# Splitting the first norm's 32 modulation blocks between TensorE (20) and VectorE (12) in a streaming encoder step

## The chip, the cores and the metric

The kernel runs on one core of one Trainium2 chip. The metric is the device time of one execution in microseconds (us). All arithmetic is in float32. The engines are named as in the profile: PE (TensorE; PEld is its weight loads), DVE (VectorE), ACT (ScalarE), POOL (GpSimd) and SP (SyncE, which here only issues the loads of the weight stream).

## The reference

One layer of an encoder for 512 prompt tokens and 32 sample tokens, each group with its own condition vector `c`. Only the head of it matters here:

```python
mod = jax.nn.silu(c) @ w_ada + b_ada          # (2, 6 * 2048)
shift1, scale1, gate1, shift2, scale2, gate2 = jnp.split(mod, N_MOD, axis=-1)
h = rms_norm(x) * (1 + scale1) + shift1       # shift and scale of a token's own group
proj = h @ w_in                               # everything else hangs on h
```

`shift1` and `scale1` are 2 x 2048 columns of `mod`, that is 32 blocks of 128 columns for each of the two condition vectors. After them come attention in two forms, a merge, and a mixture of 16384 single-neuron experts.

## The kernel before

**The weight stream.** All weights lie in memory as blocks of 128 x 2048 floats (1 MB), `wstream`, in an order that the list `SEQ` gives. SP loads position n of `SEQ` into slot n % 4 of the tile `ring` as soon as that slot's semaphore `w_used` says that the block four positions earlier has been used. SP works through the list in order: a position whose slot is still in use holds back all later ones.

**The first norm's blocks** are positions 0 to 31 of the stream. All 32 are "row" blocks: PE multiplies the condition vectors `cT` (after SiLU, 128 x 2 at a time) with a block in 16 matmuls (`ada_row`), which gives a row of 2 x 128 in PSUM. ACT copies four such rows to SBUF (`copy_rows`, in `rows_trip`), PE turns them into columns (`ada_cols`), and DVE adds the bias and writes them to `mod` (`mod_out`). Four blocks make a trip, and there are eight trips, six in a first part and two in a second (`A_PARTS`).

**Another way to do a block** stands in the kernel already, for the modulation blocks of the later stages: `mod_block`. There the block is stored transposed (`ada_t`), and DVE multiplies it with the condition rows `crow` (both vectors, each copied to all 128 partitions) and sums along the rows. That takes four products of 512 columns for the first vector, one of 2048 for the second, and two short instructions.

**Beside the blocks**, in the same stretch: ACT issues the loads of `x_t` in four pieces, one (two loads, 512 and 576 KB) after each of its first four trips. DVE squares the pieces (`squares(0)` to `squares(3)`), sums the squares over the channels (L1291), and signals `sq_ok`. PE adds up over the partitions (`sumsq`), DVE and ACT make the reciprocal root from that (`norm`, `root`), and DVE multiplies x with it (`scaled`, 32 instructions). In the kernel before, PE runs `sumsq` after six trips, and `norm` and `scaled` run while PE does the last two. After the last trip DVE makes the factors `cf` (`coefs`), and only then ACT applies factor and shift channel block by channel block (ACT's `norm`), PE following it with the first projection.

**The condition rows** `crow` are loaded by ACT after its fifth trip (2 MB, one row copied to 128 partitions), and ACT takes their SiLU after its `norm`.

Each engine runs its list in order, and an instruction that waits holds back everything behind it on that engine.

Of the kernel before, what the change touches and what calls it, by code (L numbers as in the profile page):

```python
# [6 lines left out]
D, TP, TS, PAST = 2048, 512, 32, 128  # L7
T = TP + TS
P = 128
KC = D // P  # L10
# [5 lines left out]
CG = (0, 2 * P, T)  # L16
# [8 lines left out]
RING = 4  # L25
# [7 lines left out]
ADA_A = 2 * KC  # L33
# [16 lines left out]

GT = ((0, 1), (2, 3, 4))
KT = ((0, 1), (0, 1, 2, 3, 4, 5))
SEQ, AT, UNIT = list(range(ADA_A)), {}, {}


def place(g, kind, j, b):
    AT[g, kind, j] = len(SEQ)
    SEQ.append(b)


def unit(*key):
# [85 lines left out]
def build(nc, wstream, x_t, c_t, c_rows, b_ada, g1, g2, kvg, final_g, fbias, lat_cache, kr_cache, kf_cache, vf_cache,  # L147
          logf_cache, keys, peer_u, peer_v, aug_ones, consts, outs):
    F32, U32 = mybir.dt.float32, mybir.dt.uint32
    ACT, ALU, AX = mybir.ActivationFunctionType, mybir.AluOpType, mybir.AxisListType  # L150
# [8 lines left out]
    with ExitStack() as ctx:  # L159
# [7 lines left out]
        ring = sb("ring", [P, RING, D])  # L167
        first = sb("first", [P, GR * D])
        hg = [first[:, 0:2 * D].rearrange("p (k t) -> p k t", k=KC), sb("h_last", [P, KC, WG[1]])]
# [33 lines left out]
        late = sb("late", [P, 3 * D])  # L203
# [53 lines left out]
        cT = sb("cT", [P, KC, 2])  # L257
# [3 lines left out]
        mod = sb("mod", [P, N_MOD, 2])  # L261
        cf = sb("cf", [P, KC, 2])
        rstd = sb("rstd", [P, T])
# [22 lines left out]
        pb = [quads[i // 4][:, (i % 4) * 512:(i % 4 + 1) * 512] for i in range(8)]  # L286


        w_in = [sem(f"w_in{r}") for r in range(RING)]
        w_used = [sem(f"w_used{r}") for r in range(RING)]  # L290
        small_in = sem("small_in")
        c_in, cst_in, bada_in = sem("c_in"), sem("cst_in"), sem("bada_in")
# [47 lines left out]
        block = ctx.enter_context(nc.Block())  # L340

        NSMALL = 7
        A_PARTS = ((0, ADA_A // 4 - 2), (ADA_A // 4 - 2, ADA_A // 4))

        def later(i):

# [46 lines left out]
        def _(pe):  # L393
            def mm(out, lhsT, rhs, start=True, stop=True):
                return nc.tensor.matmul(out, lhsT, rhs, start=start, stop=stop)  # L395
# [2 lines left out]
                p = in_.shape[0]  # L398
                return nc.tensor.transpose(out, in_, ident[0:p, 0:p])  # L399

            def blk(base, j, i=0, per=4):

                b = base + j
                pe.wait_ge(w_in[b % RING], 16 * (b // RING + 1) + 16 * (per // RING) * i)
                return b % RING

            def used(ins, slot):
                ins.then_inc(w_used[slot], 1)

            def ada_row(base, j, i, ps):  # L410

                s = blk(base, j, i)
                for k in range(KC):
                    last = mm(ps, cT[:, k, :], ring[:, s, k * P:(k + 1) * P], k == 0, k == KC - 1)
                last.then_inc(ada_ok, 1)
                pe.drain().then_inc(w_used[s], 1)

            def ada_cols(n, blocks, batch, ps):

                pe.wait_ge(row_ok, blocks)  # L420
                pe.wait_ge(col_ok, batch)
                for j in range(n):
                    last = mm(ps[:, 2 * j:2 * j + 2], mrow[:, j, :], ident[0:2, 0:2])
                last.then_inc(col_ps, 1)

            def sumsq():

                for hf in range(2):
                    mm(pb[hf][:, 0:WG[hf]], cn["ones"], rstd[:, CG[hf]:CG[hf + 1]]).then_inc(ssq_ok, 1)


            pe.wait_ge(silu_ok, 1)
            for t0, t1 in A_PARTS:
                with pe.Fori(t0, t1) as i:
                    for j in range(4):
                        ada_row(0, j, i, pb[2 + j][0:2, 0:P])
                    pe.wait_ge(cst_in, 16)
                    ada_cols(4, 4 * i + 4, i + 1, pb[6])
                if t0 == 0:
                    pe.wait_ge(sq_ok, 1)  # L440
                    sumsq()


            def block_at(key):
# [354 lines left out]
        def _(act):  # L799
            def a(out, in_, fn=ACT.Copy, **kw):  # L800
                return nc.scalar.activation(out, in_, fn, **kw)  # L801

            act.dma_start(cT[:, :, :], c_t).then_inc(c_in, 16)
            act.dma_start(cst[:, :], consts).then_inc(cst_in, 16)
            act.dma_start(bad[:, :], b_ada).then_inc(bada_in, 16)
            act.wait_ge(c_in, 16)
            a(cT[:, :, :], cT[:, :, :], ACT.Silu).then_inc(silu_ok, 1)

            def root(n, c0, c1):

# [22 lines left out]
            def rows_trip(i):  # L833
                copy_rows(4, 4 * i + 4, i + 1, [pb[2 + j][0:2, 0:P] for j in range(4)])
# [11 lines left out]
            act.dma_start(aug_k_dram[:, 0, :], aug_ones).then_inc(aug_st, 16)  # L846
            rows_trip(4)
            act.dma_start(latT[:, :, T:NKEY], lat_cache).then_inc(cache_in, 16)
            act.dma_start(late[:, 0:2 * D], c_rows.to_broadcast([P, 2 * D])).then_inc(crow_in, 16)
            rows_trip(5)  # L850
            root(0, 0, T)
            with act.Fori(*A_PARTS[1]) as i:
                rows_trip(i)
            norm(0, 0, AFFINE[0] + AFFINE[1], 1)
            act.wait_ge(crow_in, 16)
            a(late[:, 0:2 * D], late[:, 0:2 * D], ACT.Silu).then_inc(crow_ok, 1)

            def keep_unit(key, dst, m, w, **kw):
                act.wait_ge(proj, unit_done(key))
# [355 lines left out]
        def _(dve):  # L1215
            v = nc.vector


            def mod_out(n, batch, idx, ps):

                dve.wait_ge(col_ps, batch + 2)
                v.tensor_tensor(mod[:, bass.ds(idx, n), :], ps.rearrange("p (n g) -> p n g", g=2),
                                bad[:, bass.ds(idx, n)].rearrange("p (n o) -> p n o", o=1).to_broadcast([P, n, 2]),
                                ALU.add).then_inc(col_ok, 1)

            def mod_block(idx):

                n = AT[0, "mod", idx]
                sl = n % RING
                dve.wait_ge(w_in[sl], 16 * (n // RING + 1))  # L1230
                for c in range(4):
                    cc = slice(c * 512, (c + 1) * 512)
                    v.tensor_tensor_reduce(out=prod, in0=ring[:, sl, cc], in1=crow[:, 0, cc], scale=1.0, scalar=0.0,  # L1233
                                           op0=ALU.mult, op1=ALU.add, accum_out=part[:, 0, c:c + 1])
                    dve.drain()
                v.tensor_tensor_reduce(out=ring[:, sl, :], in0=ring[:, sl, :], in1=crow[:, 1, :], scale=1.0, scalar=0.0,  # L1236
                                       op0=ALU.mult, op1=ALU.add, accum_out=msum[:, 0, 1:2]).then_inc(w_used[sl], 1)
                v.reduce_sum(msum[:, 0, 0:1], part[:, 0, :], AX.X)
                dve.drain()
                v.tensor_scalar(mod[:, idx, :], msum[:, 0, :], bad[:, idx:idx + 1], None, ALU.add)  # L1240
                dve.drain()

            def norm(n, parts):
                for q, (ps, c0, c1) in enumerate(parts):
                    dve.wait_ge(ssq_ok, n + q + 1)
                    v.tensor_scalar(rstd[:, c0:c1], ps[:, 0:c1 - c0], 1.0 / D, EPS, ALU.mult, ALU.add)
                dve.drain()
                c0, c1 = parts[0][1], parts[-1][2]
                v.reciprocal(rstd[:, c0:c1], rstd[:, c0:c1])
                dve.drain().then_inc(var_ok, 1)  # L1250

            def scaled(n, groups):

                dve.wait_ge(rstd_ok, n + 1)
                with dve.Fori(0, KC) as k:
                    for g in groups:
                        last = v.tensor_tensor(hg[g][:, bass.ds(k, 1), :].rearrange("p o t -> p (o t)"),
                                               og[g][:, bass.ds(k, 1), :].rearrange("p o t -> p (o t)"),
                                               rstd[:, CG[g]:CG[g + 1]], ALU.mult)
                    last.then_inc(hn_ok, 1)  # L1260
# [14 lines left out]
            def squares(k):  # L1275
                dve.wait_ge(x_in[k], 32)
                for g in range(2):
                    xs = og[g][:, 4 * k:4 * k + 4, :]
                    v.tensor_tensor(hg[g][:, 4 * k:4 * k + 4, :], xs, xs, ALU.mult)

            for t0, t1 in A_PARTS:
                if t0 == 0:
                    for i in range(t1):
                        if i == 0:
                            dve.wait_ge(bada_in, 16)
                        if 1 <= i <= 4:
                            squares(i - 1)
                        if i == 5:
                            dve.drain()
                            for g in range(2):  # L1290
                                v.reduce_sum(rstd[:, CG[g]:CG[g + 1]], hg[g][:, :, :].rearrange("p k t -> p t k"), AX.X)  # L1291
                            dve.drain().then_inc(sq_ok, 1)
                        mod_out(4, i, 4 * i, pb[6][:, 0:8])
                    norm(0, [(pb[g], CG[g], CG[g + 1]) for g in range(2)])
                    scaled(0, (0, 1))
                else:
                    with dve.Fori(t0, t1) as i:
                        mod_out(4, i, 4 * i, pb[6][:, 0:8])
            dve.drain()
            dve.wait_ge(small_in, 16 * NSMALL)  # L1300
            coefs(g1T, KC)
# [690 lines left out]
```

## Time and profile before

| | |
|---|---|
| median of 3 runs | 4361.13 us (4360.34 to 4372.6) |
| the profiled execution | 4392.54 us, with a span of 4390.8 us |
| mean granted TensorE clock | 0.894 |
| PE busy | 3427.2 us, 78% of the span |
| DVE busy | 2913.4 us, 66% |
| ACT busy | 402.8 us, 9% |
| DMA | 1442.07 MB, mean 328 GB/s |

The profiled execution is one run with the profiler on, and its times are read from the span's start. "Busy" is the time in which an engine executed; a share over the whole span says little on a stage of 140 us at its head. The granted clock is a share of full speed: 1.00 is 2.4 GHz, 0.50 is 1.2 GHz.

### The profile page before, as it was taken

The page shows a single profiled execution, that of the slowest core. Times are in us where ns is not written, and L with a number is a line of the kernel's source. Part 1 is how long each engine was busy: PE and PEld are TensorE (multiplying, and loading weights), DVE is VectorE, ACT ScalarE, POOL GpSimd, SP SyncE. Part 2 cuts the span into 40 slices and gives each one's busy share as a digit, 9 for nine tenths or more (in the row PEclk, how much of TensorE's full clock was granted, in tenths as well). Part 3 has the DMA queues.
Part 4 walks back from the last instruction along what each step waited for, and adds up shares of the span by engine and source line. Part 5 has one row for each costly group of instructions (what it writes and reads, how often), then busy time and mean ns, then how long its engine had stood idle before and what let it go on. Part 6 is the DMA issues. An engine that isn't in the chain of part 4 may idle for free.

```text
span 4390.8 us, 40764 instructions
## 1 busy us (share of the span) xinstructions
PE 3427.2 (78%) x14537; PEld 2532.4 (58%) x14537; DVE 2913.4 (66%) x3916; ACT 402.8 (9%) x987; POOL 1344.0 (31%) x1094
## 2 busy tenths in 40 slices
PE   8899889999989999999996989899999995200000
PEld 6565678887745546467764667677777774100000
DVE  2264442238677876666677769876655657779998
ACT  0311110000212111010000011001100000000000
POOL 0000000000024544444344412322322226667775
PEclk9999999999999999989998999999999997555555
DMA  9567555556368998999999956789999999889998
GB/s 343 181 249 266 197 190 192 192 216 271 144 243 329 391 393 344 390 371 398 415 419 414 395 206 235 284 321 423 415 424 424 424 424 390 338 346 392 401 409 337
DMA packets 254902, 1442.07 MB, mean 328 GB/s; under 512 B 34800, under 2 KB 82944, under 8 KB 85632
## 3 DMA queue, kind: packets, MB, share of 16 engines
q0 software_dynamic: 128288, 874.71, 49.2%
q1 hardware_dynamic: 68832, 501.25, 29.4%
q10 hardware_dynamic: 57632, 64.21, 4.2%
q8 instruction: 81, 1.33, 0.1%
q14 instruction: 69, 0.57, 0.0%
HBM read 1393.14 MB, written 46.96 MB: 328 GB/s over the span
## 4 chain that ended last, share of the span: by engine, by line
PE 54%; DVE 21%; DMA 11%; issue 7%; DVEq 2%; another core or an unknown queue 2%; PEld 1%; POOL 1%; ACT 1%; PEldq 1%; ACTq 0%; SPq 0%
PE pq L395 53%; DVE pq L1652 10%; DMA first<-peer_u,experts 5%; DMA first<-peer_v,experts 4%; DVE late L1652 2%; DMA ring<-wstream 2%; DVE first L1642 1%; PEld pq L395 1%; POOL first L1812 1%; DVE stage L1233 1%; PE pq L399 1%; DVE ring L1236 1%; ACT arena L801 1%; DVE arena L1464 1%
## 5 line engine op out<-in xcount | busy, mean ns | idle before, releaser
L395 PE MATMUL pq<-h_last,ring 128*128 128x256 f32 (+3 forms) x6688 | 1595.6, 397 | 198.0 <-issue 154.2
L395 PEld LDWEIGHTS pq<-h_last,ring 128*128 128x128 f32 (+2 forms) x6688 | 1258.0, 191 | 528.4 <-issue 233.6
L1812 POOL DMA_INDIRECT first<-peer_u,experts x288 | 454.7, 1579 | 1854.9 <-DVEq L1519 1265.4
L1812 POOL DMA_INDIRECT first<-peer_v,experts x436 | 527.9, 1211 | 1020.6 <-DVEq L1653 904.6
L1652 DVE SCALAR_TENSOR_TENSOR late<-first,wts,late 128x2048 f32<-128x2048 f32 x254 | 597.2, 2351 | 258.2 <-DMA first<-peer_v,experts 247.2
L395 PE MATMUL pq<-first,ring 128*128 128x256 f32 (+2 forms) x3104 | 708.5, 387 | 33.0 <-DMA ring<-wstream 15.8
L1642 DVE CUSTOM_DVE_ANT_0 first<-first,late 128x2048 f32<-128x2048 f32 x256 | 582.4, 2291 | 202.1 <-DMA first<-peer_u,experts 193.8
L395 PEld LDWEIGHTS pq<-first,ring 128*128 128x128 f32 (+2 forms) x3104 | 577.7, 189 | 157.8 <-issue 44.3
L1652 DVE SCALAR_TENSOR_TENSOR pq<-first,wts,pq 128x2048 f32<-128x2048 f32 x146 | 343.9, 2355 | 25.2 <-issue 7.3
L395 PE MATMUL pq<-arena,ring 128*128 128x256 f32 (+2 forms) x1216 | 301.8, 406 | 48.0 <-DVEq L1426 30.1
L801 ACT ACTIVATE arena<-pq 128x256 f32<-128x256 f32 (+12 forms) x431 | 163.2, 406 | 1657.0 <-PE pq L395 1445.5
L395 PEld LDWEIGHTS pq<-arena,ring 128*128 128x128 f32 x1216 | 230.5, 193 | 118.4 <-issue 59.5
L1826 POOL DMA_INDIRECT got<-dots_dram,at_dot x256 | 250.5, 978 | 86.4 <-issue 86.4
L1652 DVE SCALAR_TENSOR_TENSOR pq<-ring,wts,pq 128x2048 f32<-128x2048 f32 x108 | 254.4, 2355 | 29.7 <-DMA ring<-peer_v,experts 16.5
L1233 DVE CUSTOM_DVE_ANT_0 stage<-ring,late 128x512 f32<-128x512 f32 x256 | 177.0, 692 | 50.1 <-DMA ring<-wstream 16.8
L1422 DVE TENSOR_TENSOR arena<-arena,pq 128x256 f32<-128x256 f32 (+1 forms) x32 | 14.0, 437 | 251.9 <-ACTq L1087 250.9
L395 PE MATMUL pq<-arena 128*128 128x256 f32 (+12 forms) x592 | 153.2, 384 | 19.5 <-ACT arena L801 18.3
L1236 DVE CUSTOM_DVE_ANT_0 ring<-ring,late 128x2048 f32<-128x2048 f32 x64 | 146.7, 2292 | 8.0 <-issue 0.9
L395 PE MATMUL pq<-ring,h_last 128*128 128x512 f32 (+1 forms) x288 | 141.6, 623 | 2.9 <-issue 2.9
L395 PEld LDWEIGHTS pq<-arena 128*128 128x128 f32 (+4 forms) x592 | 90.3, 188 | 78.0 <-issue 42.4
L801 ACT ACTIVATE stage<-pq 128x256 f32<-128x256 f32 x128 | 49.0, 383 | 880.9 <-PE pq L395 749.1
L395 PE MATMUL pq<-o_last,ring 128*128 128x288 f32 x512 | 128.4, 409 | 1.3
(190 smaller groups left out, 2006.7 us busy)
## 6 DMA issues: line engine op xcount, KB each, us to landing
ring<-wstream SPq DMA_DIRECT2D x478, 1024.0 KB
dots_dram<-wts ACTq DMA_DIRECT2D x8, 2048.0 KB, 8.1
dots_dram<-stage ACTq DMA_DIRECT2D x128, 128.0 KB
first<-peer_v,experts POOLq DMA_INDIRECT x436
first<-peer_u,experts POOLq DMA_INDIRECT x288
got<-dots_dram,at_dot POOLq DMA_INDIRECT x256
out<-arena ACTq DMA_DIRECT2D x6, 512.0 KB, 10.0
o_last<-x_t ACTq DMA_DIRECT2D x5, 576.0 KB, 7.5
```

The lines of the kernel that those rows point to most:

```text
L395: return nc.tensor.matmul(out, lhsT, rhs, start=start, stop=stop)
L399: return nc.tensor.transpose(out, in_, ident[0:p, 0:p])
L801: return nc.scalar.activation(out, in_, fn, **kw)
L1233: v.tensor_tensor_reduce(out=prod, in0=ring[:, sl, cc], in1=crow[:, 0, cc], scale=1.0, scalar=0.0, op0=ALU.mult, op1=ALU.add, accum_out=pa ...
L1236: v.tensor_tensor_reduce(out=ring[:, sl, :], in0=ring[:, sl, :], in1=crow[:, 1, :], scale=1.0, scalar=0.0, op0=ALU.mult, op1=ALU.add, accu ...
L1422: v.tensor_tensor(s0, s0, pb[4 * q + 2][:, 0:w], ALU.mult)
L1464: v.max_index(ind[q][:, 8:16], val[q][:, 8:16], rest[q])
L1642: v.tensor_tensor_reduce(out=row, in0=row, in1=h2, scale=1.0, scalar=0.0, op0=ALU.mult, op1=ALU.add, accum_out=wts[:, col:col + 1]).then_i ...
L1652: v.scalar_tensor_tensor(acc, row, w, acc, ALU.mult, ALU.add)
L1812: g.indirect_dma_start(out=slots[slot], out_offset=None, in_=peer_u if kind == "u" else peer_v, in_offset=bass.IndirectOffsetOnAxis(ap=exp ...
L1826: g.indirect_dma_start(out=got[:, i % LAPS, e:e + 1], out_offset=None, in_=dots_dram.rearrange("e (t o) -> (e t) o", o=1), in_offset=bass. ...
```

## The change

The 32 blocks are split: blocks 0 to 19 stay row blocks on PE, and blocks 20 to 31 are stored transposed and done by DVE with `mod_block`. In the stream they alternate in groups of eight positions: row, row, mod, row, row, mod, row, mod, so that the mods stand at positions 2, 5, 7, 10, 13, 15, 18, 21, 23, 26, 29 and 31. PE has five trips instead of eight, written out without a loop, and then waits for `sq_ok` and runs `sumsq`. ACT loads the condition rows third, before the bias, and takes their SiLU ahead of its first trip. DVE waits for them first of all, and its list is written out: three mods, a trip's `mod_out`, a piece of squares, and so on. `norm` and `scaled` come after the last block.

```diff
-SEQ, AT, UNIT = list(range(ADA_A)), {}, {}
+ADA_PE = 20
+SEQ, AT, UNIT = [], {}, {}
...
+for _i in range(ADA_A // 8):
+    for _k, _j in (("row", 0), ("row", 1), ("mod", 0), ("row", 2), ("row", 3), ("mod", 1), ("row", 4), ("mod", 2)):
+        _b = 5 * _i + _j if _k == "row" else ADA_PE + 3 * _i + _j
+        place(0, _k, _b, _b)
...
-            for t0, t1 in A_PARTS:
-                with pe.Fori(t0, t1) as i:
-                    for j in range(4):
-                        ada_row(0, j, i, pb[2 + j][0:2, 0:P])
-                    pe.wait_ge(cst_in, 16)
-                    ada_cols(4, 4 * i + 4, i + 1, pb[6])
-                if t0 == 0:
-                    pe.wait_ge(sq_ok, 1)
-                    sumsq()
+            for i in range(ADA_PE // 4):
+                for j in range(4):
+                    ada_row(4 * i + j, pb[2 + j][0:2, 0:P])
+                pe.wait_ge(cst_in, 16)
+                ada_cols(4, 4 * i + 4, i + 1, pb[6])
+            pe.wait_ge(sq_ok, 1)
+            sumsq()
...
             act.dma_start(cst[:, :], consts).then_inc(cst_in, 16)
+            act.dma_start(late[:, 0:2 * D], c_rows.to_broadcast([P, 2 * D])).then_inc(crow_in, 16)
             act.dma_start(bad[:, :], b_ada).then_inc(bada_in, 16)
             act.wait_ge(c_in, 16)
             a(cT[:, :, :], cT[:, :, :], ACT.Silu).then_inc(silu_ok, 1)
+            act.wait_ge(crow_in, 16)
+            a(late[:, 0:2 * D], late[:, 0:2 * D], ACT.Silu).then_inc(crow_ok, 1)
...
-            act.dma_start(late[:, 0:2 * D], c_rows.to_broadcast([P, 2 * D])).then_inc(crow_in, 16)
-            rows_trip(5)
             root(0, 0, T)
-            with act.Fori(*A_PARTS[1]) as i:
-                rows_trip(i)
             norm(0, 0, AFFINE[0] + AFFINE[1], 1)
-            act.wait_ge(crow_in, 16)
-            a(late[:, 0:2 * D], late[:, 0:2 * D], ACT.Silu).then_inc(crow_ok, 1)
...
+            def mods(i):
+                for j in range(3):
+                    mod_block(ADA_PE + 3 * i + j)
+
+            def rows_out(i):
+                mod_out(4, i, 4 * i, pb[6][:, 0:8])
+
+            dve.wait_ge(bada_in, 16)
+            dve.wait_ge(crow_ok, 1)
+            mods(0)
+            rows_out(0)
+            squares(0)
+            mods(1)
+            rows_out(1)
+            squares(1)
+            squares(2)
+            mods(2)
+            rows_out(2)
+            squares(3)
+            dve.drain()
+            for g in range(2):
+                v.reduce_sum(rstd[:, CG[g]:CG[g + 1]], hg[g][:, :, :].rearrange("p k t -> p t k"), AX.X)
+            dve.drain().then_inc(sq_ok, 1)
+            mods(3)
+            rows_out(3)
+            rows_out(4)
+            norm(0, [(pb[g], CG[g], CG[g + 1]) for g in range(2)])
+            scaled(0, (0, 1))
...
-        put(ada(j))
+        put(ada(j) if j < ADA_PE else ada_t(j))
```

## Rows read from the trace of the kernel before

**Rows 1.** Stretches: busy us (instructions) by engine, granted clock, DMA share, GB/s
```profile
core 0: us, PE busy (x) PEld busy (x) DVE busy (x) ACT busy (x) POOL busy (x), PEclk, DMA share, GB/s
6.40:142.30 135.90, 128.52 (x1092) 93.82 (x1092) 42.52 (x55) 10.40 (x35) 0.00 (x0) 1.00 0.88 325
4.00:20.00 16.00, 13.33 (x96) 9.01 (x96) 0.00 (x0) 0.76 (x3) 0.00 (x0) 1.00 1.01 407
142.00:148.00 6.00, 4.16 (x5) 1.85 (x6) 0.00 (x0) 5.70 (x14) 0.00 (x0) 0.50 0.28 117
```
**Rows 2.** Chain of waits, in order of time: start us, length us, what
```profile
6.46 6.28 PE pq L395 x32
12.84 3.65 PE pq L395 x32
...
24.46 4.63 PE pq L395 x40
...
143.84 29.97 PE pq L395 x64
```
**Rows 3.** Timeline: fourth row's copy in trip 2, then squares(1)
```profile
40.40 0.27 ACT L801 ACTIVATE mrow<-pq 2x128 f32<-2x128 f32 x1 [3.50 <-PE pq L395]
...
48.26 1.23 DVE L1279 TENSOR_TENSOR first<-first 128x1024 f32<-128x1024 f32 x1 [6.21 <-DMA o_last<-x_t]
...
49.40 1.35 DVE L1279 TENSOR_TENSOR h_last<-o_last 128x1152 f32<-128x1152 f32 x1
```
**Rows 4.** Timeline from the sums of squares to ACT's norm
```profile
91.18 7.12 DVE L1291 TENSOR_REDUCE rstd<-first 128x256 f32<-128x4096 f32 x1
...
98.22 8.02 DVE L1291 TENSOR_REDUCE rstd<-h_last 128x288 f32<-128x4608 f32 x1
...
106.19 1.04 PE L395 MATMUL pq<-cst,mrow 2*128 2x2 f32 x8 [0.44 <-ACT mrow L801]
...
107.89 0.94 DVE L1246 TENSOR_SCALAR rstd<-pq 128x256 f32<-128x256 f32 x2 [0.46 <-PE pq L395]
...
113.54 0.42 DVE L1257 TENSOR_TENSOR first<-first,rstd 128x256 f32 x1 [1.07 <-ACT rstd L801]
...
124.45 0.45 DVE L1257 TENSOR_TENSOR h_last<-o_last,rstd 128x288 f32 x1
...
141.50 0.18 DVE L1264 TENSOR_SCALAR cf<-mod 128x32 f32<-128x32 f32 x1
...
142.30 0.60 ACT L801 ACTIVATE first<-first,mod,cf  x1 [2.44 <-DVEq L1267]
```
**Rows 5.** Timeline of one mod_block of a later stage, and the start of the next
```profile
220.51 0.69 DVE L1233 CUSTOM_DVE_ANT_0 stage<-ring,late 128x512 f32<-128x512 f32 x1 [0.17 <-issue]
...
223.76 2.29 DVE L1236 CUSTOM_DVE_ANT_0 ring<-ring,late 128x2048 f32<-128x2048 f32 x1
...
226.55 0.69 DVE L1233 CUSTOM_DVE_ANT_0 stage<-ring,late 128x512 f32<-128x512 f32 x1
```
**Rows 6.** DMA issues up to 150 us: KB each, us from issue to landing
```profile
late<-c_rows ACTq DMA_DIRECT2D x1, 2048.0 KB, 13.7
cst<-consts ACTq DMA_DIRECT2D x1, 1130.5 KB, 10.0
...
arena<-lat_cache ACTq DMA_DIRECT2D x1, 256.0 KB, 8.0
```
**Rows 7.** Timeline of ACT: the issues of those loads, and the SiLU of the rows
```profile
1.21 0.45 ACTq L804 DMA_DIRECT2D cst<-consts  x1
...
89.44 0.64 ACTq L848 DMA_DIRECT2D arena<-lat_cache  x1
...
90.11 0.63 ACTq L849 DMA_DIRECT2D late<-c_rows  x1
...
164.31 3.62 ACT L801 ACTIVATE late<-late 128x4096 f32<-128x4096 f32 x1
```
**Rows 8.** Chain of waits: a slot given back by a mod_block, to the next projection
```profile
232.14 0.33 SPq L384
...
232.51 6.88 DMA ring<-wstream
```

More of the change, by code:

```diff
@@ L342, in build @@
         NSMALL = 7
-        A_PARTS = ((0, ADA_A // 4 - 2), (ADA_A // 4 - 2, ADA_A // 4))
         def later(i):
@@ L399, in tr, with ada_row @@
                 return nc.tensor.transpose(out, in_, ident[0:p, 0:p])
[L401 to L405, printed above, removed]
             def used(ins, slot):
                 ins.then_inc(w_used[slot], 1)
-            def ada_row(base, j, i, ps):
-                s = blk(base, j, i)
+            def ada_row(b, ps):
+                n = AT[0, "row", b]
+                pe.wait_ge(w_in[n % RING], 16 * (n // RING + 1))
                 for k in range(KC):
-                    last = mm(ps, cT[:, k, :], ring[:, s, k * P:(k + 1) * P], k == 0, k == KC - 1)
+                    last = mm(ps, cT[:, k, :], ring[:, n % RING, k * P:(k + 1) * P], k == 0, k == KC - 1)
                 last.then_inc(ada_ok, 1)
-                pe.drain().then_inc(w_used[s], 1)
+                pe.drain().then_inc(w_used[n % RING], 1)
             def ada_cols(n, blocks, batch, ps):
@@ L1279, in squares @@
                     v.tensor_tensor(hg[g][:, 4 * k:4 * k + 4, :], xs, xs, ALU.mult)
[L1281 to L1298, printed above, removed]
+            def mods(i):
[24 more added lines that the diff above has]
+            scaled(0, (0, 1))
             dve.drain()
```

## The prediction

> **What bounds the kernel now.** I read the busy times by stretch first, since the change touches only the head of the program. Up to 142.3 us PE is busy 128.5 of 135.9 us at granted clock 1.00, DVE 42.5, ACT 10.4, and the DMA engines 0.88 [rows 1]. So PE bounds this stretch, DVE has 93 us to spare, and the DMA engines are not far behind: while they have all the work they can take, they move 407 GB/s [rows 1], at which 32 blocks (33.6 MB) and about 8.5 MB of other loads need some 103 us.
>
> The chain of waits confirms it: it runs through PE's row blocks, one after another. A block takes 3.65 us, 3.76 from start to start, only the first takes 6.28, and the block behind a trip's transposes 4.63 with them [rows 2]. It ends in the factors at 141.50, ACT's norm at 142.30 and PE's first projection at 143.84, which holds PE for 30 us [rows 2, 4]. From there on every stage hangs on the one before. So I take the start of ACT's norm, 142.3 us, as the stage's end, and what moves it as what moves the whole time, one for one.
>
> Last, the timeline says what the end of the stage hides: sums of squares from 91.18 to 106.2, then root and scaling from 107.89 to 124.9, all under PE's blocks [rows 4].
>
> **What is removed.** Twelve row blocks of 3.76 us and three trips' overhead (about 1.4 us each: copy 0.27, transposes 0.98 and the gaps) leave PE, 49 us. If PE were all, the stage would end near 93 us. It isn't.
>
> **What DVE gets.** A mod_block starts at 220.51, the next at 226.55: 6.04 us each, and its slot comes free at the end of the 2.29 us product, 5.5 us after its start [rows 5]. Its list until the last block:
> - 12 mod_blocks: 72.5 us
> - four pieces of squares, 2.5 us each (48.26 to 50.75) [rows 3]: 10.0
> - the sums of squares, 91.18 to 106.24 [rows 4]: 15.1
> - four small additions of a trip, about 0.25 each: 1.0
>
> That is 98.6 us. Then comes what was hidden and is not any more. PE's fifth transposes wait for `col_ok` of the fourth trip, which DVE gives only after its last three mods. From such transposes to norm's first instruction it is 106.19 to 107.89, 1.7 us, and 0.15 for the hop. From there to the end of the scaling 107.89 to 124.90, 17.0. Factors and the hop to ACT, 141.50 to 142.30 with a little ahead of it, 1.0 [rows 4]. Together 19.9.
>
> **When DVE starts.** It waits for the SiLU of the condition rows (3.62 us) [rows 7]. Their load now stands behind the constants, which land at 1.21 + 10.0 = 11.2 [rows 6, 7]. Before, it landed 6.4 us after the load ahead of it (90.11 + 13.7 = 103.8 against 89.44 + 8.0 = 97.4) [rows 6, 7]; that gives 17.6 as one bound, and its whole 13.7 us after the constants 24.9 as the other. By bytes: four blocks, constants and rows are 7.45 MB, at 407 GB/s [rows 1] from about 2 us on, 20.3. I take 19.5, nearer to the bytes, as the head of the program keeps the DMA engines full. With SiLU and hops DVE starts at 23.3 (21.4 to 28.7).
>
> One page bears on this: the Trainium skill, DMA: Bandwidth & Descriptors, section Queues, rings and completion order, says that each DMA engine goes round its queues packet by packet, so two queues with work share it. By equal halves of 407 GB/s the rows would land about 10.3 us after the constants, at 21.5, and the sum would be 2 us more; the 6.4 us above is better than half.
>
> **Without any wait** the stage would end at 23.3 + 98.6 + 19.9 = 141.8, where it ends at 142.3 now. DVE becomes the bound, and the 49 us are used up before a single wait.
>
> **The waits.** The ring has four slots and is filled in order, so a mod that DVE hasn't reached holds back all positions behind it. A slot given back at 232.1 had its second block in line there at 239.4, 7.3 us later [rows 8]; a block is 1.05 MB, 2.5 us at 407 to 426 GB/s, so the first in line takes about 4.8.
> - *The third mod of each group* (7, 15, 23, 31) is second in line behind a row block that wants the first mod's slot: there 5.5 + 7.3 = 12.8 us after the first mod's start, wanted after 12.1. So 0.7 us, four times; in the first two groups a piece of x (1.1 MB, up to 2.7 us) shares the engines, for which I add 2 each. Together 6.8.
> - *squares(2)* wants the third piece of x, which ACT issues only after row 11. That row is position 17, whose slot DVE frees with position 13. From that release: 4.8 for the load, two row blocks 7.5, one of them probably at the low clock (2.6 more), and from a trip's last copy to the next squares 7.9 us (40.40 to 48.26) [rows 3]: 20.2 to 22.8. DVE in that time has the rest of its mod, the third mod with its wait, an addition and squares(1), 12.0. Wait 9.5.
> - *squares(3)* wants the fourth piece, issued after row 15, position 24, third in line behind position 18. 22 lands after 4.8, a cold row 6.3, a warm one 3.7, then 7.9: 22.7. DVE has 13.5. Wait 9.2.
>
> Together 25.5. All other waits of DVE come out at zero: position 10, 13, 18, 21, 26 and 29 are in the ring when it comes to them, and its first and second pieces of x are there.
>
> **What costs nothing.** The late SiLU with its table load ran on ACT from 163.0 to 168 under PE's projection (143.84 to 173.8) [rows 2, 7]: gone, no gain; if that cover were gone it would be 5 us. Small loads for `coefs`, the bias (now behind the rows) and the cache load come up to 60 us later, yet are wanted only after DVE's start or after the end of the stage. ACT's copies of the first four rows now stand behind the SiLU, until 23.2: the fourth row is not done sooner. PE's wait for the ring costs PE 50 us of idling, which nobody waits for except as counted.
>
> **Sum.** 141.8 + 25.5 = 167.3 against 142.3: **25 us more**. The profiled execution would go from 4392.5 to 4417; it is 31 us above the median of the runs, 0.7%, so on their scale 4361.1 + 25 = **4386 us**.
>
> **The rivals.** What this kernel's measurement can tell from no change is about 0.3%, 13 us.
>
> *A. The waits are hidden* (the other side: no change). If ACT's loads of x come in while DVE is busy, the end is 141.8, and the time 4361; with the rows landing at either bound, 4359 to 4366. It decides at a sum of waits and late start of 13 us. For it: x takes 7.9 us here beside a busy stream, and could take less when the ring stands still. Against it: with 5 us instead of 7.9, no x in the way of the mods and no cold row, still 2.8 + 5 + 5 remain, about 13. Chance 0.12, with a stage delay that later stages swallow, for which I see no slack in the chain of waits.
>
> *B. PE runs at the low clock throughout.* PE would idle some 40% of the stretch in pieces. After 2.8 us of standing still its granted clock was 0.50 in the stretch from 142 to 148 us [rows 1], and a block at the head took 6.28 instead of 3.65 [rows 2]. If all rows cost 6.28, a trip's four rows come up to 10.5 us later, and both late pieces of x with it, less the 5.2 counted: 16 us more, 4402. Against it: four blocks in a row ran warm after the first here, and rows come in pairs and threes in the new order. The Trainium skill, TensorE: Matmul & The Clock Gate, section HAM oscillation — how this bites in real kernels, tells of a kernel with thin matmuls whose short bursts between loads each began at half rate; by that rule it would be this rival. The row at 142 us agrees with it for one burst, and whether it holds for each is open. Chance 0.2.
>
> *C. The intended gain.* DVE would have to finish 13 us sooner than now: at a mod_block of 4.9 us and no wait. Nothing in the rows is as short; 0.03.
>
> **Chances.** The forecast as worked out (4373 to 4397) 0.65, B 0.2, A 0.12, C 0.03. Faster by over 0.3% 0.03, within 0.3% 0.13 (A and the low edge of the forecast), slower 0.84. Range: low end 4367 leaves out most of A; high end 4406 takes in B with a late start.
>
> **What would show it.** In the profile after: DVE's first mod_block at 21 to 29 us; 6.04 us from one to the next where blocks wait in the ring; DVE idle ahead of the squares of the third and fourth piece on the load of x, and ahead of the third mod of a group on the stream; PE at half its former share and its blocks partly 6.3 us long; the DMA engines idle for stretches; root and scaling after the last mod; ACT's norm at 160 to 183 us. It would be wrong if DVE found its blocks and its x there, or if what follows ACT's norm took another time than before.

## The result and the profile after

Median 4390.96 us (4390.66 to 4399.85, five runs) against 4361.13 us before (4345.38 to 4372.60, five runs): ratio 1.0072, interval 1.0047 to 1.0098, so 20 to 43 us slower. Forecast were 4386 us, 25 us more than before. The profiled execution of before took 4392.54 us, 20 us more than the slowest of these five; that of after, 4390.66 us, is one of its five. In before PE stands twice near its end, 37 and 63 us ahead of its last two blocks of this kind, where after does not. Timeline of PE, of before, then of after:

```profile
3665.98 7.14 PE L395 MATMUL pq<-h_last,ring 128*128 128x256 f32 x32 [0.26 <-issue]
3710.33 9.62 PE L395 MATMUL pq<-h_last,ring 128*128 128x256 f32 x32 [37.21 <-issue]
3782.57 9.34 PE L395 MATMUL pq<-h_last,ring 128*128 128x256 f32 x32 [62.61 <-issue]
```

```profile
3702.59 7.14 PE L401 MATMUL pq<-h_last,ring 128*128 128x256 f32 x32 [0.26 <-issue]
3710.07 7.17 PE L401 MATMUL pq<-h_last,ring 128*128 128x256 f32 x32 [0.34 <-issue]
```

Until then before is 36.6 us ahead (3665.98 against 3702.59 for the same block); at the end of its span it is 1.9 us behind. So the two spans don't compare, the stages do.

The stage's end, first. ACT's norm began at 142.30 us [rows 4]; it now begins at 179.52, 37.2 us later. What follows passes that on: the first gather of the expert stage begins at 1300.16 us, before at 1265.85, 34.3 us later. Timeline of POOL, of after:

```profile
1300.16 1.07 POOL L1818 DMA_INDIRECT first<-peer_u,experts  x1 [1299.70 <-DVEq L1525]
```

Busy time by stretch, of after, columns as in [rows 1]:

```profile
6.40:142.30 135.90, 82.13 (x640) 57.43 (x640) 75.14 (x126) 8.34 (x20) 0.00 (x0) 0.84 0.71 281
122.00:148.00 26.00, 0.00 (x0) 0.00 (x0) 24.03 (x20) 0.00 (x0) 0.00 (x0) 0.53 0.03 7
```

In the same 135.9 us PE is busy 82 us instead of 128.5, DVE 75 instead of 42.5, and the DMA engines fell from 0.88 to 0.71. Over the stretch no engine is full any more. In the second row nothing but DVE works, and the DMA engines move 7 GB/s: DVE holds the slots, so the stream has nowhere to go.

The timeline of DVE, of after, and the first instruction of ACT's norm. L1229 opens a mod_block, L1275 a piece of squares; in brackets DVE's idle time ahead of it and what ended it:

```profile
22.30 0.69 DVE L1229 CUSTOM_DVE_ANT_0 stage<-ring,late 128x512 f32<-128x512 f32 x1 [20.81 <-ACT late L800]
...
28.37 0.69 DVE L1229 CUSTOM_DVE_ANT_0 stage<-ring,late 128x512 f32<-128x512 f32 x1
...
35.49 0.69 DVE L1229 CUSTOM_DVE_ANT_0 stage<-ring,late 128x512 f32<-128x512 f32 x1 [1.20 <-DMA ring<-wstream]
...
50.29 1.23 DVE L1275 TENSOR_TENSOR first<-first 128x1024 f32<-128x1024 f32 x1 [8.62 <-DMA o_last<-x_t]
...
66.77 0.69 DVE L1229 CUSTOM_DVE_ANT_0 stage<-ring,late 128x512 f32<-128x512 f32 x1 [2.10 <-DMA ring<-wstream]
...
86.29 1.22 DVE L1275 TENSOR_TENSOR first<-first 128x1024 f32<-128x1024 f32 x1 [10.95 <-DMA o_last<-x_t]
...
101.58 0.69 DVE L1229 CUSTOM_DVE_ANT_0 stage<-ring,late 128x512 f32<-128x512 f32 x1 [0.91 <-DMA ring<-wstream]
...
122.62 1.23 DVE L1275 TENSOR_TENSOR first<-first 128x1024 f32<-128x1024 f32 x1 [14.86 <-DMA o_last<-x_t]
...
153.30 0.69 DVE L1229 CUSTOM_DVE_ANT_0 stage<-ring,late 128x512 f32<-128x512 f32 x1 [0.85 <-DMA ring<-wstream]
...
159.31 0.17 DVE L1218 TENSOR_TENSOR mod<-pq,bad 128x8 f32<-128x8 f32 x1
...
167.27 0.42 DVE L1253 TENSOR_TENSOR first<-first,rstd 128x256 f32 x1 [1.07 <-ACT rstd L800]
...
179.52 0.60 ACT L800 ACTIVATE first<-first,mod,cf  x1 [12.60 <-DVEq L1263]
```

It reads from top to bottom as one chain. DVE starts at 22.30 and takes 6.07 us from one mod_block to the next. It loses 5.1 us on the third mod of the four groups and 34.4 us on three pieces of x. Its last block's addition ends at 159.5, and 20.0 us of norm, scaling and factors follow. List without waits: 159.5 - 22.3 - 39.5 = 97.7 us.

The issues of x on ACT, of after; L800 is the copy of a trip's fourth row, L842 the load behind it:

```profile
30.16 0.27 ACT L800 ACTIVATE mrow<-pq 2x128 f32<-2x128 f32 x1 [3.50 <-PE pq L401]
30.17 0.43 ACTq L842 DMA_DIRECT2D first<-x_t  x1
30.63 0.58 ACTq L842 DMA_DIRECT2D o_last<-x_t  x1
...
76.74 0.27 ACT L800 ACTIVATE mrow<-pq 2x128 f32<-2x128 f32 x1 [3.49 <-PE pq L401]
...
108.58 0.27 ACT L800 ACTIVATE mrow<-pq 2x128 f32<-2x128 f32 x1 [3.49 <-PE pq L401]
```

From such a copy to the squares that want its x it was 7.9 us before [rows 3]. Here it is 20.1 (30.16 to 50.29), 9.6 (76.74 to 86.29) and 14.0 (108.58 to 122.62). The DMA view of after for 25 to 55 us tells why the first is so long (queue: packets, MB, share of the 16 engines; then issues and us to landing):

```profile
q1 hardware_dynamic: 1171, 8.43, 68.8%
q10 hardware_dynamic: 1056, 1.11, 10.5%
...
o_last<-x_t ACTq DMA_DIRECT2D x1, 576.0 KB, 19.6
first<-x_t ACTq DMA_DIRECT2D x1, 512.0 KB, 14.4
```

q1 is the ring, q10 ACT's loads. One packet of the ring carries 7.2 KB, one of x 1.05 KB. The totals show no turns by themselves, since 1056 is all that this piece has and it was under way for 20 of the 30 us; a shorter window does. From 34 to 42 us the ring moved 400 packets (2.88 MB) and x 404 (0.41 MB): equal in packets, a seventh in bytes. That is how the Trainium skill, DMA: Bandwidth & Descriptors, section Queues, rings and completion order, puts it, each DMA engine going round its queues packet by packet; the counts of these 8 us agree. From 42 to 46 us x had the larger share, 599 packets beside 135.

### The profile page after: what moved, and what is told of

Its sections match the earlier page's. It is cut to its first block, busy times and chain, and to the rows that moved or that the text cites. A ratio compares the mean times of both kernels' runs of the same rounds, so it can differ in the third digit from the quotient of the medians.

```text
span 4388.9 us, 40074 instructions
## 1 busy us (share of the span) xinstructions
PE 3380.4 (77%) x14129; PEld 2494.0 (57%) x14129; DVE 2976.8 (68%) x4057; ACT 396.8 (9%) x973; POOL 1338.7 (31%) x1094
## 4 chain that ended last, share of the span: by engine, by line
PE 38%; DMA 24%; DVE 23%; issue 5%; POOL 4%; DVEq 2%; ACT 1%; PEld 1%; PEldq 1%; ACTq 0%; SPq 0%; POOLq 0%
PE pq L401 38%; DMA first<-peer_v,experts 13%; DVE pq L1658 9%; DMA first<-peer_u,experts 8%; DVE late L1658 3%; DMA ring<-wstream 2%; POOL first L1818 2%; DVE first L1648 2%; DVE stage L1229 1%; POOL got L1832 1%; DVE ring L1232 1%; PEld pq L401 1%; PE pq L405 1%; ACT arena L800 1%; DVE arena L1470 1%
## 5 line engine op out<-in xcount | busy, mean ns | idle before, releaser
L401 PEld LDWEIGHTS pq<-h_last,ring 128*128 128x128 f32 (+2 forms) x6688 | 1254.7, 190 | 431.0 <-issue 134.4
L1658 DVE SCALAR_TENSOR_TENSOR pq<-first,wts,pq 128x2048 f32<-128x2048 f32 x146 | 343.9, 2355 | 26.6 <-DMA first<-peer_v,experts 14.3
L800 ACT ACTIVATE arena<-pq 128x256 f32<-128x256 f32 (+12 forms) x431 | 163.2, 406 | 1661.5 <-PE pq L401 1445.9
L1229 DVE CUSTOM_DVE_ANT_0 stage<-ring,late 128x512 f32<-128x512 f32 x304 | 210.2, 691 | 82.6 <-DMA ring<-wstream 23.3
L1658 DVE SCALAR_TENSOR_TENSOR pq<-ring,wts,pq 128x2048 f32<-128x2048 f32 x108 | 254.4, 2355 | 14.4 <-DMA ring<-peer_v,experts 4.2
L1232 DVE CUSTOM_DVE_ANT_0 ring<-ring,late 128x2048 f32<-128x2048 f32 x76 | 174.2, 2292 | 8.7
L401 PE MATMUL pq<-ring,cT 128*2 128x128 f32 x640 | 83.7, 296 | 67.0 <-DMA ring<-wstream 59.8
## 6 DMA issues: line engine op xcount, KB each, us to landing
o_last<-x_t ACTq DMA_DIRECT2D x5, 576.0 KB, 13.6
```

The source lines that it names most:

```text
L1658: v.scalar_tensor_tensor(acc, row, w, acc, ALU.mult, ALU.add)
```

## The experiments

Times are medians beside runs of the kernel before on the same chip; "the norm" is the start of ACT's norm (142.3 before, 179.5 with the change). Theory 1 is the forecast's sum: DVE's list is serial, and a wait or a piece of work taken off it ends the stage that much sooner. Theory 2, the rival: stream, ring and PE's order hold the stage, and what is taken off DVE comes back as another wait.

**x early, from ACT.** All pieces of x issued ahead of the rows' SiLU, and no more behind the trips:

```diff
             a(cT[:, :, :], cT[:, :, :], ACT.Silu).then_inc(silu_ok, 1)
+            for i in range(4):
+                for g in range(2):
+                    act.dma_start(og[g][:, 4 * i:4 * i + 4, :], x_t[:, 4 * i:4 * i + 4, CG[g]:CG[g + 1]]).then_inc(x_in[i], 16)
             act.wait_ge(crow_in, 16)
```

> The changed kernel, but ACT issues all four pieces of x right after the SiLU of the condition vectors, behind the condition rows and the bias, instead of one after each trip. Theory 1 (DVE's list sets the stage, and the 34.4 us that it waited for x are issue order alone): those waits go, DVE starts at 22 to 24 us as before, and ACT's norm starts at 22.3 + 97.7 + 20.0 + 5 for the third mods = 145 us, 34 less than the 179.5 of the changed kernel; time about 4357. Theory 2 (the DMA engines are what is short, and x only takes its turn among the blocks): the 4.5 MB of x push the blocks back by 11 us at the head and DVE then waits for the stream instead; ACT's norm at 160 to 175. Theory 3 (the later stages swallow or add what the head gives): the stage ends as under 1, the time stays near 4391.

4380.14 against 4368.82, ratio 1.0036 (1.0019 to 1.0053); the norm at 162.46. The waits for x are gone, as expected (0.3 us of idle time is left ahead of the squares); the start was not as expected. Timeline of ACT, then of DVE, of this run:

```profile
7.17 9.97 ACTq L810 DMA_DIRECT2D first<-x_t  x1
17.17 7.27 ACTq L810 DMA_DIRECT2D o_last<-x_t  x1
...
32.18 3.62 ACT L800 ACTIVATE late<-late 128x4096 f32<-128x4096 f32 x1 [25.78 <-issue]
...
35.94 0.69 DVE L1230 CUSTOM_DVE_ANT_0 stage<-ring,late 128x512 f32<-128x512 f32 x1 [34.45 <-ACT late L800]
```

An issue that took 0.4 to 0.6 us with the change took 10 and 7 here, with the constants, the rows and x on their way; the SiLU behind them began at 32.18, and DVE 13.6 us later than with the change. Waits for the stream of 8.0 instead of the 5.1 make up the rest of 162.

**Squares behind all mods:**

```diff
-            mods(0)
...
-            squares(3)
+            for i in range(4):
+                mods(i)
+                rows_out(i)
+            rows_out(4)
+            for i in range(4):
+                squares(i)
...
-            mods(3)
-            rows_out(3)
-            rows_out(4)
```

> The changed kernel with its loads where they were, but DVE does all twelve mods and the additions first and the four pieces of squares and the sums of squares behind them. Theory 1: no wait for x is left, ACT's norm at 22.3 + 97.7 + 5 + 20.0 = 145 us, time about 4357. Theory 2: without the pauses for squares DVE asks for eight blocks in 18.4 us, while the DMA engines need 20.6 us for eight at 407 GB/s, and the ring's order adds to it; DVE waits for the stream some 3 to 5 us per mod group more, ACT's norm at 155 to 165, time 4367 to 4377.

4385.44 against 4368.82, ratio 1.0041 (1.0024 to 1.0058); the norm at 168.02. No wait for x is left, but DVE waits 26.9 us for the stream in nine pieces and 2.0 for PE. Theory 2 is the closer one here, though 168 is beyond its 155 to 165: what is saved on x comes back as waits for the stream, 26.9 instead of 5.1.

**The condition rows' early load and SiLU alone**, in the kernel before, all 32 blocks on PE (their old places further down go):

```diff
             act.dma_start(cst[:, :], consts).then_inc(cst_in, 16)
+            act.dma_start(late[:, 0:2 * D], c_rows.to_broadcast([P, 2 * D])).then_inc(crow_in, 16)
...
+            act.wait_ge(crow_in, 16)
+            a(late[:, 0:2 * D], late[:, 0:2 * D], ACT.Silu).then_inc(crow_ok, 1)
```

> The kernel before, with only the moved load: the condition rows third in ACT's list and their SiLU ahead of the first trip. All 32 blocks stay on PE. Theories 1 and 2 both: the copies of the first trip wait for the SiLU at 22 us, where they began at 12.8, but the trip's fourth row is ready only at 24; at most 2 us later, ACT's norm at 142 to 145, time within 3 us of before. A rival by which the early 2 MB load is what costs: 5 us or more.

4366.17 against 4368.82, ratio 1.0005 (0.9984 to 1.0026); the norm at 144.05. The move alone costs 1.75 us of the 37; the rest belongs to the split with its new order.

**No products.** The twelve mod_blocks give their slot back at once:

```diff
-                    mod_block(ADA_PE + 3 * i + j)
+                    idx = ADA_PE + 3 * i + j
+                    n = AT[0, "mod", idx]
+                    dve.wait_ge(w_in[n % RING], 16 * (n // RING + 1))
+                    v.memset(mod[:, idx, :], 0.0).then_inc(w_used[n % RING], 1)
```

> The changed kernel, with the twelve mod_blocks of the first norm left out: DVE waits for each block, gives its slot back and writes zeros to its place in mod. Left out: the products, so 12 of the 32 modulation blocks are missing from the result. Theory 1 (DVE's time holds the slots and the stage): the stream runs free, the stage is set by the stream, the last piece of x (issued after row 15) and then squares, sums and the 20 us behind them: ACT's norm at 120 to 135. Theory 2: not much below 165, since the same blocks and the same x have to be moved.

4379.99 in one run; the norm at 161.46. Theory 1, on which my sum stood, falls here: some 72 us less to do on DVE brought only 18; theory 2 said "not much below 165". Timeline of DVE, of this run:

```profile
51.47 1.23 DVE L1275 TENSOR_TENSOR first<-first 128x1024 f32<-128x1024 f32 x1 [17.67 <-DMA o_last<-x_t]
...
82.84 1.23 DVE L1275 TENSOR_TENSOR first<-first 128x1024 f32<-128x1024 f32 x1 [18.87 <-DMA o_last<-x_t]
...
113.30 1.23 DVE L1275 TENSOR_TENSOR first<-first 128x1024 f32<-128x1024 f32 x1 [20.53 <-DMA o_last<-x_t]
```

But it is not simply the stream: with nothing to multiply, DVE waits 57 us for x (and 30 us ahead of the additions behind each third block, for which the view names no releaser). From one wait for x to the next it takes 31.4 and 30.5 us, with all products 36.0 and 36.3. I took the waits for part of a loop, **theory 4**: DVE waits for x and does not give back the mod slots behind it; the ring stands, since it is filled in order; PE lacks the next row; ACT's trip isn't done; the next piece of x isn't issued.

**The loop cut:** x issued by POOL, which has nothing else to do here, once the condition rows are in, and no more by ACT behind each trip.

```diff
-                for g in range(2):
-                    act.dma_start(og[g][:, 4 * i:4 * i + 4, :], ...).then_inc(x_in[i], 16)
+            pool.wait_ge(crow_in, 16)
+            for i in range(4):
+                for g_ in range(2):
+                    pool.dma_start(og[g_][:, 4 * i:4 * i + 4, :], ...).then_inc(x_in[i], 16)
```

> The changed kernel, but POOL, idle at the head, issues all of x as soon as the condition rows have landed (18.5 us); ACT issues none and is not held up by issuing. Theory 1 (issue order alone): DVE starts at 22.3 as in the changed kernel, no wait for x, some 8 us of waits for the stream as in the first experiment: ACT's norm at 22.3 + 97.7 + 8 + 20.0 = 148 us, 31 less than the changed kernel, 6 more than before; time within 10 us of before. Theory 2 (the DMA engines are short): the x pushes back the blocks, 155 to 165.

4373.10 against 4363.09, ratio 1.0023 (1.0009 to 1.0037); the norm at 154.16. Waits of this run (us in total, times, longest), and its norm:

```profile
DVE stage L1227 <- DMA ring<-wstream: 13.7, 7, 5.5
```

```profile
154.16 0.60 ACT L800 ACTIVATE first<-first,mod,cf  x1 [12.62 <-DVEq L1261]
```

That lies between theory 1's 148 and theory 2's 155 to 165. The serial sum holds once the waits are put in: start 22.2, list 97.7, waits 13.7, tail 20 make 153.6. Of the 34.4 us saved on x, 8.6 come back as waits for the stream.

The edit changes a second thing. The DMA view up to 160 us, of this run:

```profile
q0 software_dynamic: 1152, 4.46, 7.3%
```

q0 is POOL's queue: the four pieces go in 288 packets each there, in 1056 each from ACT. What of the 25.3 us is due to that was not separated; that issuing early is enough to end the waits for x is shown by the first experiment, in which the pieces still had 1056.

**The loop cut and no products:**

> The kernel of the x from POOL, and the twelve mod_blocks of the first norm left out as in the fourth experiment (12 of 32 modulation blocks missing from the result). There, with x issued after the trips, the stage still took 161.5 us. Theory 4 (a loop holds the stage: DVE, waiting for a piece of x, does not give back the slots of its blocks behind it; the ring stands; PE does not get the row after which ACT issues that piece): with x out of the loop the stream runs at the DMA engines' pace, last block near 105 us, ACT's norm at 122 to 132. Theory 2 (the DMA engines' rate is what set 161.5): 150 or more. If this comes out at 125 and the one with products at 148, DVE's products are worth some 23 us.

4342.42 in one run; the norm at 134.38, a little later than theory 4's 122 to 132 and well ahead of theory 2's 150. DVE, with little to do, waits for the stream instead (and 23.2 us more ahead of the additions, with no releaser named):

```profile
DVE mod L1280 <- DMA ring<-wstream: 40.4, 6, 10.3
```

The two edits make a square, the start of ACT's norm in us:

| | with products | without |
|---|---|---|
| x behind ACT's trips | 179.5 | 161.5 |
| x from POOL | 154.2 | 134.4 |

Taking x out of the loop is worth 25.3 or 27.1 us, 72 us of products 18.0 or 19.8. The products bring no more with the loop cut: there the stream takes the place of x as what DVE waits for.

**24 blocks on PE, 8 on DVE**, all of DVE's within the first 24 places of the stream, x from POOL, and sums, root and scaling again under PE's last eight blocks:

```diff
-ADA_PE = 20
+ADA_PE = 24
...
+for _i in range(8):
+    for _k, _b in (("row", 2 * _i), ("row", 2 * _i + 1), ("mod", ADA_PE + _i)):
+        place(0, _k, _b, _b)
+for _b in range(16, ADA_PE):
+    place(0, "row", _b, _b)
...
+                if i == 4:
+                    pe.wait_ge(sq_ok, 1)
+                    sumsq()
```

> A version that the runs point to: x from POOL, 24 blocks on PE and 8 on DVE, in the stream as row, row, mod eight times and then eight rows; DVE does two mods, an addition and a piece of squares four times, then the sums; PE adds up over the partitions after its fifth trip, and root and scaling run under PE's last trip. By the rows: DVE 22.3 + 8 x 6.05 + 10 + 15 + waits 5 to 10 = 101 to 106 at the sums' end, root and scaling 17, factors 1: 119 to 124; PE 24 x 3.76 + 6 x 1.4 + 6.5 = 105 and its waits, 110 to 120. ACT's norm at 119 to 127, 15 to 23 us before that of the kernel before; with 0.8 of the stage's difference in the time as so far, 12 to 19 us faster than before. Theory 2: the DMA engines need 103 us for the head at least, so the stream's end near 110 and the same end of the stage, or up to 135.

4349.67 against 4363.09, ratio 0.9966 (0.9953 to 0.9978): faster than both kernels, by 0.2 to 0.5% than before. The norm is at 131.98, later than the 119 to 127 expected and within theory 2's "up to 135": DVE waits 16 us for the stream. Busy time by stretch (columns as in [rows 1]), then the timelines of PE and of DVE, with the norm, of this run:

```profile
6.40:131.98 125.58, 104.31 (x820) 73.56 (x818) 84.77 (x149) 11.75 (x28) 6.19 (x8) 0.93 0.91 351
```

```profile
111.73 1.18 PE L402 MATMUL pq<-rstd,cst 128*128 128x256 f32 x4 [1.91 <-DVEq L1294]
112.84 16.60 PE L402 MATMUL pq<-ring,cT 128*2 128x128 f32 x128
```

```profile
118.11 0.43 DVE L1254 TENSOR_TENSOR first<-first,rstd 128x256 f32 x1 [1.07 <-ACT rstd L802]
...
129.02 0.45 DVE L1254 TENSOR_TENSOR h_last<-o_last,rstd 128x288 f32 x1
...
131.98 0.60 ACT L802 ACTIVATE first<-first,mod,cf  x1 [2.23 <-DVEq L1264]
```

Scaling ends at 129.5, 2.5 us ahead of ACT's norm; in the changed kernel all of it lay behind the last block. PE's last four blocks start behind the sums, which DVE ends at 111.6 instead of the 101 to 106 expected, and the 16 us for the stream are DVE's largest wait after its start; the DMA engines are at 0.91 and 351 GB/s.

**Wide rows of x.** The changed kernel, x read from inputs with the same numbers in another layout, 288 packets a piece instead of 1056:

```diff
-                for g in range(2):
-                    act.dma_start(og[g][:, 4 * i:4 * i + 4, :], x_t[:, 4 * i:4 * i + 4, CG[g]:CG[g + 1]]).then_inc(x_in[i], 16)
+                act.dma_start(first[:, 2 * D + 1024 * i:2 * D + 1024 * (i + 1)], x_w0[:, 1024 * i:1024 * (i + 1)]).then_inc(x_in[i], 16)
+                act.dma_start(o_last[:, 1152 * i:1152 * (i + 1)], x_w1[:, 1152 * i:1152 * (i + 1)]).then_inc(x_in[i], 16)
```

> The changed kernel, with the latents for the head's squares read from two extra inputs that hold the same numbers laid out so that each partition of a piece is one run of 4 KB or more instead of rows of about 1 KB; issue order and split stay as changed. Theory 5 (the queues take turns packet by packet, so that small packets get a small share while the ring's queue is full: 1171 packets of the ring moved 8.43 MB while 1056 of x moved 1.11 MB): x lands within some 8 us rather than up to 19.6, the wait before squares(0) falls from 8.6 to 0-2, before squares(2) from 10.95 to 7-9, before squares(3) from 14.9 to 10-12, and the ACT's norm begins at 164-172 instead of 179.5, the time being 8 to 15 us below that of the changed kernel. Rival (landing is set by the total of bytes ahead, whatever the packets): no change, the norm at 177-182.

4404.79 against 4364.31, ratio 1.0089 (1.0070 to 1.0107); the norm at 177.23. DMA view for 25 to 55 us, and timeline of DVE, of this run:

```profile
q1 hardware_dynamic: 1186, 8.59, 72.6%
q10 hardware_dynamic: 288, 1.11, 9.7%
...
o_last<-x_w ACTq DMA_DIRECT2D x2, 576.0 KB, 12.4
first<-x_w ACTq DMA_DIRECT2D x2, 512.0 KB, 9.0
```

```profile
43.69 1.22 DVE L1275 TENSOR_TENSOR first<-first 128x1024 f32<-128x1024 f32 x1 [2.06 <-DMA o_last<-x_w]
...
83.62 1.22 DVE L1275 TENSOR_TENSOR first<-first 128x1024 f32<-128x1024 f32 x1 [12.03 <-DMA o_last<-x_w]
...
118.85 1.22 DVE L1275 TENSOR_TENSOR first<-first 128x1024 f32<-128x1024 f32 x1 [13.73 <-DMA o_last<-x_w]
```

Half of theory 5 holds. The first piece lands in 9.0 and 12.5 us (the view's 12.4 is over two pieces) instead of 14.4 and 19.6, and 6.6 us of the first wait are gone. But the second wait is longer: DVE comes to it at 71.6 instead of 75.3, while ACT issues that piece at 75.3, in the changed kernel at 76.7. The loop kept nearly all that was saved; the norm is 2.3 us earlier, as the rival had it, and the time isn't lower than the changed kernel's.

**Wide rows in the 24 to 8 version:**

> The version with 24 blocks on PE and 8 on DVE, the last sums under PE's last blocks, x issued by POOL, now with x in the wide layout too. Theory 5: the loads of x take less of the stream's turns and land sooner, the ACT's norm begins at 126-132 instead of 132.0 and the kernel is 13 to 20 us faster than the one before. Rival (x is no longer on the path once POOL issues it early): the same as that version, 131-134 and 13 us.

4354.89 against 4364.31, ratio 0.9978 (0.9966 to 0.9990); the norm at 135.51. No gain; in the one profile of each the norm is 3.5 us later than with x as it was, and DVE's and PE's waits for the stream are 17.9 and 16.9 us instead of 16.0 and 14.4. But this run cannot decide between theory 5 and its rival: POOL's queue carried x in 1152 packets before, and carries it in 1152 here, so the layout changed what lies in memory and not the number of packets.

In the six timed runs with a split (x early, squares last, POOL, 24 to 8, wide rows, 24 to 8 wide) the median moved by 11, 17, 10, -13, 40 and -9 us where the norm moved by 20, 26, 12, -10, 35 and -7. With intervals of 5 to 8 us to either side that is compatible with one for one, but for squares last, whose 26 us lie just beyond its interval of 10 to 25.

## Why the prediction was right, and where it was off

**Direction and range held, and the mechanism in the main.** DVE's list with its waits became what ends the stage, x and the third mods were what it waited for, and root and scaling came after the last mod. 4391 lies in the forecast's own 4373 to 4397. That it is within 5 us of 4386 is partly luck: the stage came 37.2 us later where 25 were forecast, and of these the medians show 30, within an interval of 20 to 43.

**DVE's list, start and tail** were right to about a microsecond each: 97.7 for 98.6, 22.3 for 23.3, 20.0 for 19.9. Without waits the stage would end at 140.0, for 141.8 forecast. The rows landed at 18.5 (16.8 us after their issue at 1.69), between the low bound of 17.6 and the 20.3 worked out by bytes.

**The mis-sized term is the waits for x**, 18.7 forecast and 34.4 measured; with the third mods, which cost 5.1 for 6.8, it is 25.5 and 39.5. For x I took 7.9 us from a trip's copy to its squares, from [rows 3], and that row was from a stream with gaps. In before, x landed after 6.4 and 7.5 us (medians of its four pieces), in after after 8.3 and 11.3. So:
- squares(0), forecast without a wait, waited 8.6: 20.1 us from its trip's copy instead of 7.9.
- squares(2): 11.0 for 9.5. From the product that frees position 13, DVE took 11.1 us (12.0 forecast), the copy came 12.5 us after it, and x 9.6 after that.
- squares(3): 14.9 for 9.2. Copy 14.3 us after position 18's product (14.8 forecast), DVE 13.5 as forecast; the whole miss is x, 14.0 instead of 7.9.

The packets account for the first of these, as the wide rows show. Not for the last: there x took 12.8 us from copy to squares in wide rows too, while the ring was being refilled and the small loads were issued right behind it. The small loads alone don't do it: in before they stand behind the same piece, and it takes 8.05 us from copy to squares. What the refilling ring adds, alone or together with them, was not tried and stays open. Timeline of before, copy and squares of that piece:

```profile
73.09 0.27 ACT L801 ACTIVATE mrow<-pq 2x128 f32<-2x128 f32 x1 [3.50 <-PE pq L395]
...
81.14 1.23 DVE L1279 TENSOR_TENSOR first<-first 128x1024 f32<-128x1024 f32 x1 [6.41 <-DMA o_last<-x_t]
```

**One for one.** Forecast was that the stage's 25 us would be the kernel's 25; 37.2 at the stage are 34.3 at the expert gathers and 20 to 43 at the end.

**What I had not seen is that the loop closes.** The forecast followed it one way round for squares(2) and squares(3), from DVE's slot over the row and the copy to x, but then put these waits on top of DVE's list, as if less work on DVE were that much less time. The runs without products show that it isn't: 72 us off the list bring 18, while x issued early by another engine brings 25. Nor is the loop all of it. With it cut the 72 us bring 19.8, since DVE then waits 40.4 us for the stream. Either way, what is taken off DVE comes back as another wait.

**Rivals.** A needed a sum of waits and late start below 13; it was 39.5, and even with the loop cut 13.7. B: timeline of PE, of after, blocks of x32:

```profile
49.65 6.49 PE L401 MATMUL pq<-ring,cT 128*2 128x128 f32 x32 [3.70 <-DMA ring<-wstream]
...
64.34 3.65 PE L401 MATMUL pq<-ring,cT 128*2 128x128 f32 x32 [3.20 <-DMA ring<-wstream]
...
99.11 9.43 PE L401 MATMUL pq<-ring,cT 128*2 128x128 f32 x64 [13.38 <-DMA ring<-wstream]
...
150.84 5.42 PE L401 MATMUL pq<-ring,cT 128*2 128x128 f32 x32 [29.77 <-DMA ring<-wstream]
```

Five of the twenty blocks took 5.4 to 6.5 us: the first, and four behind waits of 3.70 to 29.77 us, at a granted clock of 0.55 to 0.68. The other fifteen took 3.65 to 3.8 us at 1.00, bursts of one or two behind waits of 1.25 to 3.20 us among them. So B, which had every block slow, did not come. The Trainium skill (TensorE: Matmul & The Clock Gate, section HAM oscillation — how this bites in real kernels) puts the slow start of each burst in its kernel down to the wait for data ahead of it; taken as a rule for every burst, as in B, this isn't borne out here, while the four slow blocks do stand behind the longest waits. Over the stretch the granted clock fell from 1.00 to 0.84. C, the gain that was meant, was there to be had, with fewer blocks on DVE, x from POOL and the tail hidden: 13 us. What each of the three is worth of it was not separated, and no run has x from POOL with all 32 blocks on PE; there PE's 128.5 busy us of 135.9 [rows 1] would leave it at most some 7 us, an estimate.

## What to carry to other kernels

Before work is moved to an idle engine, draw who gives whom a buffer: where one ring is filled in order for two engines, and a load that one of them wants is issued behind the other's progress, each wait is a turn of a loop, and saving work on the engine that looks like the bound brings a fraction. Issue such loads early, from an engine outside the loop, and count what the stream itself can deliver next. A load's landing time holds only for the queue state that it was read in, so look at how full the other queue will be, and what it will carry in a packet. And what was hidden under the last blocks of the old order is a cost of the new one, here 20 us, until the order is changed so that it is hidden again.

## What the runs showed of the hardware

An issue of a load is not always cheap: on ACT the third and fourth loads of x, issued with the constants (1.1 MB), the rows (2 MB) and two loads of x on the way, held the engine for 9.97 and 7.27 us, beside 0.4 to 0.6 us for the same instructions later in the changed kernel. Not each one was slow: the fifth took 0.56, the sixth 4.13. In all they put ACT's next work, and with it DVE's start, 13.6 us back.

Two queues with work had equal turns in packets (400 and 404 from 34 to 42 us), not in bytes (2.88 and 0.41 MB). With a quarter of the packets for the same bytes, the first piece of x landed 5 to 7 us sooner.

The same load of rows of about 1 KB went in 1056 packets a piece when ACT issued it and in 288 when POOL did (1152 for four pieces); in the wide layout it was 288 from either.
